# A hybrid encoder step on eight cores: VectorE joins the last own blocks of the mixing, first weight blocks come in halves, solved blocks are gathered earlier

## The chip, the cores and the metric

The kernel runs on the 8 cores of one Trainium2 chip. Every core computes a 128-token part of a 1024-token prompt, with all tokens that its part depends on, and one decode sample of 16 tokens. The metric is the device time of the slowest core in microseconds (us). Engines: PE is TensorE, DVE is VectorE, ACT is ScalarE, POOL is GpSimd, SP is SyncE, which here only issues DMAs.

## The reference, cut to what matters

One layer: a gated feed-forward half step, then a combined projection whose columns feed a sparse attention and a gated delta rule, a gated merge of both branches, a second feed-forward half step and a norm.

```python
x = x + 0.5 * swiglu(rms_norm(x, w['ffn1_norm']), ...)
h = rms_norm(x, w['mix_norm'])
(qa, ka, va, qi, ki, wi, qb, kb, vb, zb, bb, ab, gate_a, gate_b) = split_columns(h @ w['w_in'])
oa = dsa_prompt(qa, qi, wi, ka, va, ki)                  # scores, top-k of the keys, softmax over them
...
xpad = jnp.concatenate([conv_state, xc], axis=1)         # xc: qb, kb, vb side by side
yc = xpad[:, 0:t] * conv_w[0]
for j in range(1, CONV_W):                               # CONV_W = 4 taps
    yc = yc + xpad[:, j:j + t] * conv_w[j]
yc = jax.nn.silu(yc)
...
lower = jnp.where(strict, (k_beta @ k.T) * decay, 0.0)   # per head and chunk
sol = triangular_solve(eye + lower, rhs, lower=True, unit_diagonal=True)
...
merged = jax.nn.sigmoid(gate_a) * ya + jax.nn.sigmoid(gate_b) * yb
x = x + merged @ w['w_out']
x = x + 0.5 * swiglu(rms_norm(x, w['ffn2_norm']), ...)
```

## The kernel before

The program is a row of stages, each with its own buffers and one program per engine, with a barrier between them. On core 1 they are: the first feed-forward for all tokens (to about 777 us), small projections (names with `ps_`, to 848), own projections (`po_`, to 873), scores of the sparse attention (`sc_`, to 886), selection of keys and mixing projections (`sp_`, to 1052), attention (`at_`, to 1100), gated delta rule (`dl_`, to 1277), merge and second feed-forward (`mf_`, to the end).

A weight block is 128 columns of the combined projection, 512 KB, held as 8 slices (k) of 128 by 128. It is used in two parts: ACT casts the loaded block to a rounded high part (`w_hi`), a second engine subtracts the high part from the block and writes the low part (`w_lo`), and PE multiplies hidden states with both. `three_passes` (L216 on) does so for all tokens, `side_by_side` (L231) for the own 144 tokens, with two planes of the result next to each other in PSUM that have to be added later. This last step is called joining here.

*Own projections* (`project_own`, L817). SP loads blocks in turn, three ahead (L163); ACT casts (L849), DVE subtracts (L892), PE multiplies (L239), DVE joins (L885 to L886). Between its first casts and block 3, ACT keeps turned keys (L861 to L864). PE waits for the low part of a whole block before its first product.

*Selection and mixing* (`select_and_project`, L1032). The order of the blocks is a written-out table: in each of 8 rounds one block of key and value channels for all tokens (kv) and two own blocks, then four own blocks (16 to 19). The four last blocks of the table are left to the delta part, where they are called early blocks -4 to -1. The kv block goes through a causal convolution of four taps: ACT copies it from PSUM into `padded` (L1135 to L1137), multiplies taps (L1156, L1157), POOL adds the three products (L1245), ACT takes silu and, for key channels, squares (L1168, L1171); PE sums squares with a vector of ones (L1388, L1396), ACT copies the sums (L1175, L1222). POOL subtracts the low parts of kv blocks 1 to 7, DVE those of kv block 0 and of all own blocks (both L1096). An own block is copied by ACT from PSUM to `parts` (L1164) and the two halves are added there by POOL (L1259), which is its join. DVE searches the largest 256 scores of every prompt row in the meantime, eight at a time (L1290, L1295), and 68 for the sample rows (16 partitions); at the end it scales the marked scores (L1346) and adds the plane (L1349). In rounds 4 to 6 DVE also runs the convolution of the own queries: tap 0 as 8 multiplications (L1312), taps 1 to 3 as 8 multiply-adds each (L1315); two taps in round 4 (0 and 1). ACT takes their silu (L1218) and the squares (L1220) as its last work before the sums. SP waits with the load of a block until the low part of the block three places ahead of it is done.

*Delta part* (`delta`, L1781). For each of 9 tiles of tokens, PE makes rows (L1935) and products of keys, DVE takes gaps (L2161), ACT their exponentials (L2368, L2373), DVE the lower triangular block (`lower`, L2211), ACT stores it to memory (`lower_d`, L2396), SP gathers it in small blocks (`to_blocks`, L1874, four DMAs each), POOL inverts these (`solve`, L2508 to L2515), SP stores and loads the solved blocks (L1880, L1890), DVE expands them (L2227), and PE runs the recurrent step (L1984). In the beginning PE also multiplies the four early blocks (loaded by SP at L163, cast at L2428, subtracted at L193), and POOL gathers the own hidden states (L2526). DVE's first work of the stage are two planes of numbers (`dl_bar`, L2305) and two copies of triangles (L2308), written into constant buffers that later steps read.

## Time and profile before

| | us |
|---|---|
| three runs | 1462.64, 1463.05, 1587.62 |
| median | 1463.05 |
| the profiled execution | 1461.32 |
| its span on the slowest core (core 1) | 1459.5 |
| spans of the eight cores | 1452.8 to 1459.5 |
| PE busy (93% of the span) | 1359.9 |
| DVE, ACT, POOL busy | 916.1, 488.7, 259.5 |

Of the execution's own time, 1.8 us lie around the span. A row of a timeline gives the start of a group of like instructions, the time from the group's start to its end, the engine, the line, the operation with output and inputs, the number of instructions, and in brackets how long the engine stood idle before it and what released it. A name at an engine with a q (SPq, ACTq) is a DMA issue on that engine's queue: its time is that of issuing, not of the transfer.

### The profile page before, as it was taken

What the parts mean: (1) busy time and instruction counts of PE and PEld (TensorE: products, weight loads), DVE (VectorE), ACT (ScalarE), POOL (GpSimd) and SP (SyncE); (2) the same over time, 40 slices, a digit from 0 to 9 for tenths busy, and PEclk for the clock granted to TensorE, in tenths of its full rate; (3) what the DMA queues carried; (4) which work ended last, traced back from release to release, by engine and by line L of the source; (5) the groups of instructions that cost most, each with busy time, mean ns of one, the idle gap of its engine ahead of it and who ended that gap; (6) DMA issues with size and microseconds to landing.
All of it is one profiled execution on the core that took longest, in us unless ns stands there. A gap on an engine that the chain in (4) does not pass through costs nothing. (4 is left out here: it accounts for less than half of the span.)

```text
span 1459.5 us, 22262 instructions; the slowest of 8 cores (1452.8 to 1459.5 us)
## 1 busy us (share of the span) xinstructions
PE 1359.9 (93%) x8519; PEld 1264.6 (87%) x8519; DVE 916.1 (63%) x1612; ACT 488.7 (33%) x870; POOL 259.5 (18%) x436
## 2 busy tenths in 40 slices
PE   5999999999999999999999978998796798889997
PEld 5999999999999999999997867998676788889996
DVE  5455555555555555555545546899544687688876
ACT  5411121111111111111114334776563223356655
POOL 0000000000000000000001001777504676313220
PEclk9999999999999999999999999999898899999999
DMA  6211111111111111111001043222204212257773
GB/s 205 88 44 44 44 44 44 44 44 44 44 44 44 44 44 44 45 54 64 27 1 63 1 153 101 78 87 87 66 2 127 85 27 55 84 186 247 250 250 117
DMA packets 55354, 115.53 MB, mean 79 GB/s; under 512 B 19385, under 2 KB 25529, under 8 KB 54994
## 3 DMA queue, kind: packets, MB, share of 16 engines
q1 hardware_dynamic: 53666, 110.51, 23.3%
q10 hardware_dynamic: 1440, 2.43, 0.4%
q8 instruction: 68, 1.11, 0.3%
q0 software_dynamic: 144, 1.18, 0.3%
q14 instruction: 36, 0.29, 0.1%
HBM read 108.63 MB, written 5.46 MB: 78 GB/s over the span
## 5 line engine op out<-in xcount | busy, mean ns | idle before, releaser
L226 PE MATMUL ffn_p_gate<-ffn_hT,ffn_g_hi 128*128 128x352 f32 (+1 forms) x1056 | 252.8, 323 | 3.0 <-DVE ffn_hT L359 3.0
L226 PE MATMUL ffn_p_up<-ffn_hT,ffn_u_hi 128*128 128x352 f32 (+1 forms) x1056 | 251.4, 321 | 0.0
L587 DVE TENSOR_TENSOR ffn_prod<-ffn_silu,ffn_p_up 128x352 f32<-128x352 f32 (+1 forms) x66 | 34.0, 515 | 297.6 <-ACT ffn_silu L511 297.6
L226 PEld LDWEIGHTS ffn_p_gate<-ffn_hT,ffn_g_hi 128*128 128x128 f32 x1056 | 184.1, 189 | 6.7 <-DVE ffn_hT L359 3.7
L226 PEld LDWEIGHTS ffn_p_up<-ffn_hT,ffn_u_hi 128*128 128x128 f32 x1056 | 182.5, 188 | 0.1
L579 DVE SCALAR_TENSOR_TENSOR o_x<-ffn_p_down,o_x 128x512 f32<-128x512 f32 x280 | 179.6, 684 | 0.7
L226 PE MATMUL ffn_p_gate<-ffn_hT,ffn_g_lo 128*128 128x352 f32 (+1 forms) x528 | 169.8, 322 | 0.0
L226 PE MATMUL ffn_p_up<-ffn_hT,ffn_u_lo 128*128 128x352 f32 (+1 forms) x528 | 169.2, 320 | 0.0
L511 ACT ACTIVATE ffn_silu<-ffn_p_gate 128x352 f32<-128x352 f32 (+1 forms) x66 | 30.4, 461 | 388.7 <-PE ffn_p_up L226 388.7
L763 POOL MEMSET mx_small<- 128x12 f32 x1 | 0.1, 108 | 776.7 <-POOLq L124 776.7
L226 PE MATMUL ffn_p_down<-o_d_hi,o_a_hi 128*128 128x512 f32 x320 | 126.6, 396 | 0.0
L226 PE MATMUL ffn_p_down<-o_d_lo,o_a_hi 128*128 128x512 f32 x320 | 126.6, 396 | 0.0
L226 PE MATMUL ffn_p_down<-o_d_hi,o_a_lo 128*128 128x512 f32 x320 | 126.3, 395 | 0.0
L226 PEld LDWEIGHTS ffn_p_gate<-ffn_hT,ffn_g_lo 128*128 128x128 f32 x528 | 99.7, 189 | 0.0
L226 PEld LDWEIGHTS ffn_p_up<-ffn_hT,ffn_u_lo 128*128 128x128 f32 x528 | 99.3, 188 | 0.0
L226 PE MATMUL sp_p_kv<-h_hT,sp_w_hi 128*128 128x352 f32 (+1 forms) x384 | 93.5, 327 | 5.7 <-DVE sp_w_lo L1096 4.7
L249 PE MATMUL mf_p<-mf_h_hl,ea_w_hi 128*128 128x288 f32 x352 | 91.6, 341 | 1.1 <-DVE mf_h_hl L2748 1.1
L193 DVE TENSOR_TENSOR ea_w_lo<-ea_raw,ea_w_hi 128x1024 fp32r<-128x1024 f32 x60 | 79.6, 1329 | 15.9 <-ACT ea_w_hi L2657 10.2
L504 ACT CAST o_d_hi<-ffn_raw_d 128x1024 fp32r<-128x1024 f32 x22 | 23.1, 1051 | 173.9 <-PE ffn_p_down L689 173.9
L249 PE MATMUL mf_p<-mf_h_hl,ea_w_lo 128*128 128x144 f32 x352 | 76.6, 238 | 0.0
L226 PEld LDWEIGHTS sp_p_kv<-h_hT,sp_w_hi 128*128 128x128 f32 x384 | 67.4, 192 | 6.5 <-DVE sp_w_lo L1096 5.2
L226 PEld LDWEIGHTS ffn_p_down<-o_d_hi,o_a_lo 128*128 128x128 f32 x320 | 60.1, 188 | 14.5
(425 smaller groups left out, 2904.5 us busy)
## 6 DMA issues: line engine op xcount, KB each, us to landing
ea_raw<-in_w_last SPq DMA_DIRECT2D x60, 512.0 KB, 5.0
qk_w_mix<-in_w_mix SPq DMA_DIRECT2D x34, 512.0 KB, 4.0
ffn_raw_g<-in_ffn_gate SPq DMA_DIRECT2D x22, 512.0 KB, 6.0
ffn_raw_u<-in_ffn_up SPq DMA_DIRECT2D x22, 512.0 KB, 6.8
ffn_raw_d<-in_ffn_down SPq DMA_DIRECT2D x22, 512.0 KB, 5.0
mf_raw_d<-in_ffn_down SPq DMA_DIRECT2D x44, 256.0 KB, 5.5
o_x<-in_x SPq DMA_DIRECT2D x7, 512.0 KB, 12.2
lower_d<-dl_low ACTq DMA_DIRECT2D x9, 256.0 KB, 2.1
```

Of the source, the lines that this page charges most:

```text
L193: pool_or_vector.tensor_tensor(self.w_lo[:, b % self.slots], early.raw[:, b % early.slots], self.w_hi[:, b % self.slots].bitcast(F32), ALU ...
L226: mm = nc.tensor.matmul(out, stationary(k)[a], moving(k)[b], start=(start and at == 0 and i == 0), stop=(stop and 3 * at + i == n - 1))
L249: mm = nc.tensor.matmul(bank[:, 0:n], part, moving[:, 0:n], start=(start and i == 0), stop=(stop and i == 1))
L504: nc.scalar.copy(d_hi[:, n % 2], raw_d[:]).then_inc(dn_hi, 1)
L511: nc.scalar.activation(silu[:, u % 2, 0:width(g)], p_gate[u % 2][:, 0:width(g)], ACT.Silu).then_inc(silu_done, 1)
L579: nc.vector.scalar_tensor_tensor(out=xs, in0=bank[0:rows(t), :], scalar=0.5, in1=xs, op0=ALU.mult, op1=ALU.add).then_inc(added, 1)
L587: nc.vector.tensor_tensor(prod[:, u % 2, 0:width(g)], silu[:, u % 2, 0:width(g)], p_up[u % 2][:, 0:width(g)], ALU.mult).then_inc(prod_done, 1)
L763: nc.gpsimd.memset(small[:, NTP, :], 0.0).then_inc(cleared, 1)
```

## The change

There are four parts. In the own projections and at the start of the mixing, the first weight block is loaded (in the own projections), cast and subtracted in two halves of four slices, and PE begins with the first half. In the mixing, own blocks 14 to 19 are joined by DVE straight from PSUM with a reduction, with neither ACT's copy nor POOL's add; tap 0 of the query convolution goes from DVE to ACT (8 multiplications in round 3, so that DVE has taps 1, 2 and 3 in rounds 4, 5 and 6); the order of the last instructions on ACT, POOL and DVE changes with that. In the delta part SP issues the gather of the first tile's lower blocks between the early loads, ahead of the masks, the sample's state and the gain, and DVE writes its planes after the first lower block. The subtraction of the halves on DVE and the start of the mixing have the same form as the lines shown for ACT and PE in the own projections; `JOINED` is `LAST - 2`, which is 14. The diff, cut to its core:

```diff
+    def load_in_halves(self, eng, b, first_in):
+        half = KD // 2
+        eng.dma_start(self.raw[:, b % self.slots, 0:half], self.blocks_d[b][:, 0:half]).then_inc(first_in, 16)
+        eng.dma_start(self.raw[:, b % self.slots, half:KD], self.blocks_d[b][:, half:KD]).then_inc(self.loaded[b % self.slots], 16)
...
-def side_by_side(nc, out, stationary, moving, ks):
+def side_by_side(nc, out, stationary, moving, ks, of=None):
...
@@ project_own, ACT @@
+                if n == 0:
+                    act.wait_ge(first_in, 16)
+                    nc.scalar.copy(w_hi[:, 0, HALF[0]], raw[:, 0, HALF[0]]).then_inc(first_hi, 1)
+                    weights.wait(act, n)
+                    nc.scalar.copy(w_hi[:, 0, HALF[1]], raw[:, 0, HALF[1]]).then_inc(w_split_hi, 1)
+                    return
@@ project_own, PE @@
+                if n == 0:
+                    pe.wait_ge(first_lo, 1)
+                    side_by_side(nc, p_out[0][:, :, 0:NOWN], lambda k: (w_hi[:, 0, k, :], w_lo[:, 0, k, :]),
+                                 lambda k: hT[:, :, k, own], range(KD // 2), range(KD))
                 pe.wait_ge(w_split_lo, n + 1)
...
@@ select_and_project, ACT @@
+                if i == NKV - 5:
+                    act.wait_ge(own_added, HB)
+                    act.wait_ge(q_state, 1)
+                    for h in range(HB):
+                        for a, b, w in ((0, 0, P), (P, Q_RUN, SEQ_S)):
+                            nc.scalar.activation(convq[:, h, a:a + w], q_padded[:, h, b:b + w], ACT.Copy,
+                                                 scale=taps[:, h, 0:1]).then_inc(q_first, 1)
                 silu_and_square(i)
...
-            keep_own(2 * i)
             multiply(i, 1)
             split(n + 2)
-            keep_own(2 * i + 1)
             multiply(i, 2)
+            act.wait_ge(q_conv, ADDS * 2 * HB)
+            nc.scalar.activation(convq[:, :, 0:NOWN], convq[:, :, 0:NOWN], ACT.Silu).then_inc(q_silu, 1)
             multiply(i, 3)
-            for j in range(LAST, NOWN_BLOCKS):
...
+            silu_and_square(i)
+            act.wait_ge(q_silu, 1)
+            nc.scalar.activation(q_square, convq[:, :, 0:NOWN], ACT.Square).then_inc(q_squared, 1)
@@ select_and_project, POOL @@
-                    if i == NKV - 1:
-                        add_own(LAST - 3 + j)
...
-            for j in range(LAST + 1, NOWN_BLOCKS):
-                add_own(j)
@@ select_and_project, DVE @@
-            taps_beside = {NKV - 4: (0, 1), NKV - 3: (2,), NKV - 2: (3,)}
+            taps_beside = {NKV - 4: (1,), NKV - 3: (2,), NKV - 2: (3,)}
...
-            for j in range(LAST, LAST + 3):
-                split(j)
+            def join_own(j):
+                dve.wait_ge(own_done, j + 1)
+                nc.vector.tensor_reduce(gates[:, j - 2 * HB], p_own[j % 3][:, :, 0:NOWN].rearrange("p a t -> p t a"), AX.X,
+                                        ALU.add).then_inc(own_joined, 1)
...
-            for j in range(LAST + 3, NOWN_BLOCKS):
-                split(j)
-
+            for j in range(JOINED, NOWN_BLOCKS - 2):
+                split(j + 2)
+                join_own(j)
             find(sample, 1)
             nc.vector.memset(best[0:SEQ_S, 1, TOPK_S % 8:8], FILL)
             dve.drain()
             take(sample, 1)
+            for j in range(NOWN_BLOCKS - 2, NOWN_BLOCKS):
+                join_own(j)
@@ select_and_project, PE @@
-                if j >= 3:
+                if j >= 3 + JOINED:
+                    pe.wait_ge(own_joined, j - 2 - JOINED)
+                elif j >= 3:
                     pe.wait_ge(own_copied, j - 2)
@@ delta, SP @@
+            for b in range(-LEFT, 2 - LEFT):
+                early.load(sp, b)
+            to_blocks(0)
+            for b in range(2 - LEFT, early.slots - LEFT):
+                early.load(sp, b)
             sp.dma_start(masks[:], masks_in).then_inc(masks_kept, 16)
             sp.dma_start(S_s[:], state_in_d.rearrange("h k v -> k h v")).then_inc(state_in, 16)
             sp.dma_start(gain[:], delta_norm.rearrange("(p a) -> p a", a=1)).then_inc(gain_in, 16)
-            early.load(sp, -LEFT)
-            for b in range(1 - LEFT, early.slots - LEFT):
-                early.load(sp, b)
-            to_blocks(0)
@@ delta, DVE @@
                 lower(m)
+                if m == 0:
+                    planes()
```

`planes()` holds the four instructions of L2305 and L2308 unchanged.

What stands on POOL at the end of the mixing, before: convolution adds (`lt_convT`), adds of own blocks (`tk_gates` from `sp_parts`) and two copies into the tail.

```order
L1240 COPY mx_tail<-sp_padded 128x3
L1245 TENSOR_TENSOR lt_convT<-lt_convT,sp_products 128x1040
L1259 TENSOR_TENSOR tk_gates<-sp_parts 128x144
L1245 TENSOR_TENSOR lt_convT<-lt_convT,sp_products 128x1040
L1259 TENSOR_TENSOR tk_gates<-sp_parts 128x144
L1245 TENSOR_TENSOR lt_convT<-lt_convT,sp_products 128x1040
L1259 TENSOR_TENSOR tk_gates<-sp_parts 128x144
L1276 COPY mx_tail<-sp_q_padded 128x4x3
L1277 COPY mx_tail<-sp_q_padded 128x4x3
L1259 TENSOR_TENSOR tk_gates<-sp_parts 128x144 x3
```

And now:

```order
L1267 COPY sp_padded<-sp_state 128x3
L1271 COPY mx_tail<-sp_padded 128x3
L1272 COPY mx_tail<-sp_padded 128x3
L1277 TENSOR_TENSOR lt_convT<-lt_convT,sp_products 128x1040 x3
L1306 COPY mx_tail<-sp_q_padded 128x4x3
L1307 COPY mx_tail<-sp_q_padded 128x4x3
```

The six adds of own blocks 14 to 19 are gone; the three convolution adds of the last round follow one another.

What stands on DVE there, before: subtractions of own blocks 16 to 18, one search of the sample's scores (`sp_best`, `qk_scores` with 16 partitions), the subtraction of block 19, the last search.

```order
L1096 TENSOR_TENSOR sp_w_lo<-qk_w_mix,sp_w_hi 128x1024 x3
L1290 MAX sp_best<-qk_scores 16x8
L1295 MATCH_REPLACE qk_scores<-sp_best,qk_scores 16x280
L1096 TENSOR_TENSOR sp_w_lo<-qk_w_mix,sp_w_hi 128x1024
L1290 MAX sp_best<-qk_scores 16x8
L1342 MEMSET sp_best 16x4
L1295 MATCH_REPLACE qk_scores<-sp_best,qk_scores 16x280
```

And now:

```order
L1318 MAX sp_best<-qk_scores 16x8
L1323 MATCH_REPLACE qk_scores<-sp_best,qk_scores 16x280
L1126 TENSOR_TENSOR sp_w_lo<-qk_w_mix,sp_w_hi 128x1024
L1366 TENSOR_REDUCE tk_gates<-sp_p_own 128x144
L1126 TENSOR_TENSOR sp_w_lo<-qk_w_mix,sp_w_hi 128x1024
L1366 TENSOR_REDUCE tk_gates<-sp_p_own 128x144
L1126 TENSOR_TENSOR sp_w_lo<-qk_w_mix,sp_w_hi 128x1024
L1366 TENSOR_REDUCE tk_gates<-sp_p_own 128x144
L1126 TENSOR_TENSOR sp_w_lo<-qk_w_mix,sp_w_hi 128x1024
L1366 TENSOR_REDUCE tk_gates<-sp_p_own 128x144
L1318 MAX sp_best<-qk_scores 16x8
L1376 MEMSET sp_best 16x4
```

The search has moved ahead of the subtraction of block 16, a join (`tk_gates` from `sp_p_own`) follows each subtraction, for the block two places ahead, and the joins of blocks 18 and 19 follow behind these rows.

What stands on SP at the start of the delta part, before: masks, the sample's state, the gain, the four early blocks (`ea_raw`), the gathers of the first two tiles (`dl_solved` from `lower_d`, four DMAs each).

```order
L1893 DMA dl_masks<-in_constants 128x384
L1894 DMA ea_S_s<-in_state_delta 128x4x128
L1895 DMA dl_gain<-in_delta_norm 128x1
L163 DMA ea_raw<-in_w_mix 128x1024 x4
L1874 DMA dl_solved<-lower_d 8x16x16 x8
```

And now:

```order
L163 DMA ea_raw<-in_w_mix 128x1024 x2
L1920 DMA dl_solved<-lower_d 8x16x16 x4
L163 DMA ea_raw<-in_w_mix 128x1024 x2
L1944 DMA dl_masks<-in_constants 128x384
L1945 DMA ea_S_s<-in_state_delta 128x4x128
L1946 DMA dl_gain<-in_delta_norm 128x1
L1920 DMA dl_solved<-lower_d 8x16x16 x4
```

The first gather has moved past two early blocks, the masks, the state and the gain; these are now issued behind the gather's wait for the first store.

## Rows read from the trace of the kernel before

**Rows 1.** Timeline, core 1, own projections: start, us, engine, line, operation [idle <-releaser].

```profile
854.69 1.04 ACT L849 CAST po_w_hi<-qk_w_mix 128x1024 fp32r<-128x1024 f32 x1 [7.14 <-DMA qk_w_mix<-in_w_mix]
855.92 1.05 ACT L849 CAST po_w_hi<-qk_w_mix 128x1024 fp32r<-128x1024 f32 x1 [0.19 <-DMA qk_w_mix<-in_w_mix]
...
864.40 1.05 ACT L849 CAST po_w_hi<-qk_w_mix 128x1024 fp32r<-128x1024 f32 x1 [1.90 <-DMA qk_w_mix<-in_w_mix]
...
855.76 3.69 DVE L892 TENSOR_TENSOR po_w_lo<-qk_w_mix,po_w_hi 128x1024 fp32r<-128x1024 f32 x3 [8.87 <-ACT po_w_hi L849]
...
857.04 0.61 PE L239 MATMUL po_p_out<-h_hT,po_w_hi 128*128 128x288 f32 x1 [6.38 <-DVE po_w_lo L892]
```

**Rows 2.** Lines by form, core 1: out<-in xcount | busy us, mean ns | idle.

```profile
L2663 ACT CAST mf_d_hi<-mf_raw_d 128x512 fp32r<-128x512 f32 x44 | 26.7, 616 | 12.8 <-PE mf_p L249 8.2 <-DMA mf_raw_d<-in_ffn_down 4.4
...
L239 PE MATMUL sp_p_own<-h_hT,sp_w_hi 128*128 128x288 f32 x128 | 35.9, 359 | 5.7 <-DVE sp_w_lo L1096 4.2 <-ACT sp_parts L1164 1.5
...
L2614 DVE TENSOR_TENSOR mf_d_lo<-mf_raw_d,mf_d_hi 128x512 fp32r<-128x512 f32 x22 | 14.5, 687 | 3.1 <-ACT mf_d_hi L2663 2.7
```

**Rows 3.** Timeline of core 1, start and first rounds of the mixing, PE and DVE.

```profile
888.89 0.95 PE L226 MATMUL sp_p_kv<-h_hT,sp_w_hi 128*128 128x352 f32 x2 [4.70 <-DVE sp_w_lo L1096]
...
931.03 1.74 DVE L1096 TENSOR_TENSOR sp_w_lo<-qk_w_mix,sp_w_hi 128x1024 fp32r<-128x1024 f32 x1 [1.66 <-ACT sp_w_hi L1127]
```

**Rows 4.** Timeline of core 1, mixing, DVE and POOL around tap 0.

```profile
989.96 4.16 DVE L1312 TENSOR_SCALAR lt_convq<-sp_q_padded,sp_taps 128x128 f32<-128x128 f32 x8
...
1007.82 2.36 DVE L1096 TENSOR_TENSOR sp_w_lo<-qk_w_mix,sp_w_hi 128x1024 fp32r<-128x1024 f32 x2 [0.50 <-issue]
...
990.81 2.41 POOL L1096 TENSOR_TENSOR sp_w_lo<-qk_w_mix,sp_w_hi 128x1024 fp32r<-128x1024 f32 x1
...
1005.54 2.37 POOL L1096 TENSOR_TENSOR sp_w_lo<-qk_w_mix,sp_w_hi 128x1024 fp32r<-128x1024 f32 x1
```

**Rows 5.** Timeline of core 1, tail of the mixing, POOL, DVE, ACT.

```profile
1035.16 2.42 POOL L1245 TENSOR_TENSOR lt_convT<-lt_convT,sp_products 128x1040 f32<-128x1040 f32 x1 [3.57 <-ACT sp_products L1157]
1037.53 1.48 POOL L1259 TENSOR_TENSOR tk_gates<-sp_parts 128x144 f32<-128x144 f32 x1
...
1036.05 2.61 DVE L1096 TENSOR_TENSOR sp_w_lo<-qk_w_mix,sp_w_hi 128x1024 fp32r<-128x1024 f32 x1 [0.33 <-ACT sp_w_hi L1127]
...
1039.82 2.60 DVE L1346 TENSOR_SCALAR qk_scores<-qk_scores 128x1024 f32<-128x1024 f32 x2
1042.51 3.24 DVE L1349 TENSOR_TENSOR qk_scores<-qk_scores,sp_padded 128x1024 f32<-128x1024 f32 x1
...
1044.70 1.07 ACT L1168 ACTIVATE lt_convT<-lt_convT 128x1040 f32<-128x1040 f32 x1 [1.94 <-POOL lt_convT L1245]
...
1047.91 0.68 ACT L1220 ACTIVATE sp_products<-lt_convq 128x576 f32<-128x576 f32 x1
1051.36 0.17 ACT L1222 COPY mx_sums<-sp_p_sum 128x4 f32<-128x4 f32 x1 [2.77 <-PE sp_p_sum L1397]
```

**Rows 6.** Timeline of core 1, start of the delta part, by engine.

```profile
1101.23 2.08 PE L1935 MATMUL dl_front<-const,dl_g_cols 128*128 128x128 f32 x8 [0.45 <-POOL dl_g_cols L2486]
...
1103.98 0.68 DVE L2161 TENSOR_TENSOR dl_gap<-dl_front,mx_cum 128x512 f32<-128x512 f32 x1
...
1107.27 0.33 ACTq L2396 DMA_DIRECT2D lower_d<-dl_low  x1
...
1115.56 4.52 SPq L1874 DMA_DIRECT2D dl_solved<-lower_d  x8
...
1118.77 0.12 POOL L2508 MEMSET dl_solved<- 32x16 f32 x1 [8.13 <-DMA dl_solved<-lower_d]
...
1125.03 0.45 DVE L2311 TENSOR_REDUCE tk_gates<-dl_p_z 128x144 f32<-128x288 f32 x1
...
1136.58 1.83 PE L1984 MATMUL dl_p_z<-dl_Y,dl_low 128*128 128x128 f32 x7 [7.07 <-DVE dl_Y L2227]
```

**Rows 7.** The page's part 6: KB each, median us from issue to landing.

```profile
lower_d<-dl_low ACTq DMA_DIRECT2D x9, 256.0 KB, 2.1
```

More of the change, by code:

```diff
@@ L237, in side_by_side @@
         passes = [(hi, slice(0, 2)), (lo, slice(0, 1))]
-        for i, (part, planes) in enumerate(reversed(passes) if at == last else passes):
-            mm = nc.tensor.matmul(out[:, planes], part, both[:, planes], start=(at == 0 and i == 0),
-                                  stop=(at == last and i == 1))
+        for i, (part, planes) in enumerate(reversed(passes) if k == of[-1] else passes):
+            mm = nc.tensor.matmul(out[:, planes], part, both[:, planes], start=(k == of[0] and i == 0),
+                                  stop=(k == of[-1] and i == 1))
     return mm
@@ L1124, in split @@
                 weights.wait(act, Q_BLOCKS + n)
+                if n == 0:
+                    for half, done in zip(HALF, (first_hi, w_split_hi)):
+                        nc.scalar.copy(w_hi[:, 0, half], raw[:, Q_BLOCKS % RAW, half]).then_inc(done, 1)
+                    return
                 if n >= HI:
@@ L1306, in convolve_queries @@
                 dve.wait_ge(q_state, 1)
-                steps = 2 * HB * j
+                steps = 2 * HB * (j - 1)
                 for h in range(HB):
```

72 lines of the change are left out of this document (43 added, 29 removed).

## Prediction

> **What bounds the kernel now.** The profile was read in this order: the page's busy row, which has PE at work for nearly all of the span, so that an edit on another engine pays only where PE stands still; then the timeline of the slowest core in each of the four stages that the change touches, engine by engine, asking at each start of PE (or, in the gated delta part, of POOL) what released it. PE stands still in four places that the change touches.
>
> The own projections: ACT waits 7.14 us for the first weight block and casts it at 854.69, DVE subtracts at 855.76, PE starts at 857.04 after 6.38 us of idleness [rows 1]. The reader is to see a chain DMA, cast, subtract, PE, with every link a whole block long. The start of the mixing is the same chain without the DMA: PE begins at 888.89, after 4.70 us in which DVE's subtraction came last [rows 3]. The tail of the mixing: its last act is ACT's copy of the sums at 1051.36, which waits for PE's sums, these for the query's square, and this stands on ACT behind a silu that waited 1.94 us for POOL's last convolution add; POOL puts own-block adds, as the one of 1.48 us at 1037.53, between the convolution adds [rows 5]. The delta part: PE's step 0 waits 7.07 us before 1136.58 for what POOL's solve delivers; POOL could start to solve only at 1118.77, 8.13 us idle, since the first store of a lower block, issued at 1107.27, let SP gather only at 1115.56 [rows 6].
>
> **The change part by part.** The sum is made against the profiled execution, 1461.32 us with a span of 1459.5; the median of three runs is 1463.05, 1.7 above it, and the forecast is that median less the sum. Durations are of core 1.
>
> *Own projections, first block in halves.* A cast of half a block takes 0.62 us (a whole one 1.04), a subtraction of half a block on DVE 0.69 (three whole ones 3.69) [rows 1, 2]. If the first half lands no earlier than the whole block did, PE may start at 854.69 + 0.62 + 0.69 = 856.0, 1.0 earlier. Blocks land some 1.2 us apart (ACT's second cast waits for its DMA until 855.92), so a half may land 0.6 to 0.8 earlier, which makes 1.8. One more issue on SP's queue (0.33 us for one on ACT's [rows 6]) puts blocks 1 and 2 back by as much; block 1 is wanted on PE a whole block after the first, so this is hidden, and costs 0.3 if it is not. Not all of it flows through: block 4's cast waited 1.90 us for its own load [rows 1], which is issued when an earlier low part is done. I take 1.0, between 0.3 and 1.7.
>
> *Mixing, first block in halves.* The block is in SBUF already, and 1.04 + 1.23 becomes 0.62 + 0.69 ahead of PE: 1.0, between 0.3 and 1.2, since the second half's cast runs beside the first half's subtraction. It is kept: DVE still waits 1.66 us for ACT's cast at 931.03 [rows 3], so what sets the pace until there is PE and the casts behind it, and all of it moves.
>
> *Tap 0 from DVE to ACT.* Eight DVE instructions of 4.16 us go, eight of ACT come, in a stretch where ACT waits for others. They are not worth 4.16: POOL's split of a block runs from 990.81 to 993.22, inside them, and the next DVE subtraction that PE needs began at 1007.82, when another such split of POOL, from 1005.54, came to its end at 1007.91 [rows 4]. Without tap 0, tap 1 stands in its place before the same split and ends about where tap 0 ended, at 994.1; what is saved is a tap's own time without the wait, under 2 us, and it brings that DVE subtraction to 1006 or so, into the second split, where it waits as before. So I take 0, with 0 and 4.2 as bounds (below nothing would need a longer ACT chain, and ACT waits there). The Trainium skill, page "SBUF — State Buffer", section "Who interferes with whom", says that VectorE and GpSimd share one port pair, locked for the whole instruction, when VectorE reads two inputs from SBUF. DVE's start at 1007.82 beside the end of POOL's split agrees; by that rule this part gives nothing, by busy time alone 4.16.
>
> *Mixing tail.* Six ACT copies and six POOL adds go; six reductions on DVE come, 0.45 each by the same shape in the delta part [rows 6], 2.7 in all, in gaps where DVE waited for casts. The chain that ends the stage is then: POOL's add 1035.16 to 1037.58; DVE's subtraction of block 19, spread over 2.61 from 1036.05, slips in until 1038.66; two adds of 2.4 to 1043.5; silu 1.07 to 1044.6; the query's square 0.68 to 1045.3 (its silu comes earlier now); PE's sums 2.77 to 1048.1, against 1051.36 [rows 5]: 3.3. Late next is DVE: block 19 on PE takes about 2.2 (128 products in 35.9 us, 8 to a block [rows 2]) after 1038.66, its join ends at 1041.3, the two final scalings take 2.60, the addition of the plane at most 3.24: 1047.1, covered by 1 us. And DVE's last small search but one now stands ahead of block 16's subtraction, so the last load is issued about 1.2 later; of that up to 1.2 may come back as PE's wait. Range 2.0 to 4.8.
>
> *Delta start.* DVE's four planes stood ahead of the first gap, which began at 1103.98, while PE's rows for it were done at 1101.23 + 2.08 = 1103.31; now they stand behind the first lower block, so its store is issued 0.65 earlier, at 1106.6 [rows 6]. Its landing took 8.3 us (1107.27 to 1115.56), with four early blocks of 512 KB in the queues; the median store took 2.1 [rows 7]. Only two of the four are ahead of it now: bounds 8.3 and 2.1, and I take 3.5, near the lower, as two blocks issued from 1100.1 on should be mostly through. So SP gathers at 1110.1, and with the same 3.21 from there to POOL the solve starts at 1113.3, 5.5 earlier; the 17.8 us from solve to step 0 (1118.77 to 1136.58) are POOL and small DMAs and stay. Step 0 comes at 1131.1. Range 1 to 7. The two later blocks, masks and state follow the gather from about 1112 on; the early gate blocks on PE that need them must end before 1131, and if they don't, late next is PE itself (rival d).
>
> Sum: 1.0 + 1.0 + 0 + 3.3 + 5.5 = 10.8; the low ends make 3.6, the high ends 18.9. Forecast 1463.05 - 10.8 = 1452.2 us, 0.7% faster.
>
> **The rivals.**
> (a) *Tap 0 pays.* If POOL's splits fall elsewhere in the new order (their place depends on adds that DVE locks out), DVE's chain moves by up to 4.2 and PE's waits for low parts behind it shrink. For it: PE waits there for DVE. Against: the two splits [rows 4]. Time 1452.2 - 4.2 = 1448.0.
> (b) *The store lands as late as before.* If its 8.3 us are not the early blocks' doing but the first store's own (POOL's gather of hT stays ahead of it), the delta part gives only 0.65. For it: half of the queued bytes stay. Against: the median of 2.1. Time 1452.2 + 4.9 = 1457.1. The Trainium skill, page "DMA: Bandwidth & Descriptors", section "Issuing engines are not separate DMA queues", says that transfers of all issuers run on the same engines and interleave. The store at four times its median while SP's blocks are under way agrees; by that rule the store gains as the bytes ahead of it go, by a fixed price of the first store it does not.
> (c) *The tail ends on DVE.* Joins and the postponed subtraction delay the last load and with it block 19 and the scalings; the gain is 1 in place of 3.3: 1454.5. The same time within 2 us has the case that the halves bring nothing because they land together.
> (d) *SP's queue is blocked,* the other side. The last two early blocks now stand behind SP's wait for the first store. From an issue near 1112 they must land, be cast, subtracted and multiplied (1.04 + 1.23 + 2.2 = 4.5) before step 0: this decides from a landing at 1126.6 on and eats the whole sum at 1137.4, 25 us after the issue, where the store's 8.3 was long; at 30 us the time is 1468. Against it: after 1116 little else is queued.
>
> **How the numbers follow.** Forecast 0.50 (own range 1449 to 1455), (a) 0.16, (b) 0.17, (c) 0.13, (d) 0.04. The range reaches to (a) and (b), 1445 to 1458.5, and leaves out the ends met together and (d). What a measurement of this kernel can tell from no change is about 2%, 29 us; no case but the far end of (d) gets near it, so within 2% has 0.98 and each side 0.01.
>
> **What would show it.** Right: PE's first block of the own projections starts about 1 us earlier against the stage's first DMA issue, that of the mixing 1 us earlier against ACT's first cast; DVE's subtraction near 1007 still begins at the end of POOL's split; ACT's copy of the sums comes some 3 us nearer to PE's last kv block; POOL's first solve starts 13 us after the delta part begins (18.7 before) and step 0 some 31 us after it (36.5). Wrong: the solve at 17 us or later (b), PE idle ahead of its early gate blocks (d), DVE's plane addition as the last act of the mixing (c), or time that comes back as a new wait in the stages after, which nothing here touches.

## The result and the profile after

The changed kernel takes 1453.45 us at the median (1452.43 to 1454.37, four runs), the kernel before 1462.85; the ratio is 0.9938, with an interval of 0.9926 to 0.9950. That is 9.4 us or 0.6% by the medians, 9.1 by the ratio (7.3 to 10.8 by its interval), against 10.8 forecast; the time lies inside the range. Ratios leave out executions in which other things disturbed a die, and where too few are left for one, only the times inside the profile are told.

A change of this size, spread over four stages, is best read stage by stage. The same marks were taken from the timelines of all eight cores, in every profile; the medians of the cores, in us:

| from, to | before | after | gain | forecast |
|---|---|---|---|---|
| own projections: first weight load to the scores' first load | 24.4 | 23.4 | 1.0 | 1.0 |
| mixing: first DMA issue to PE's first block | 2.38 | 1.42 | 0.96 | 1.0 |
| mixing: PE's first block to ACT's copy of the sums | 162.1 | 158.5 | 3.6 | 3.3 |
| delta part: begin to POOL's first solve | 17.5 | 12.9 | 4.6 | 5.5 |
| delta part: begin to the merge's first load | 175.1 | 171.4 | 3.7 | 5.5 |

Attention, and the merge with the second feed-forward, which the change does not touch, took 47.8 and 182.2 before, 47.4 and 182.2 after. The stages make 9.3, and the whole 9.4.

The rows of after are those of core 1, as before. The own projections; they answer to [rows 1]:

```profile
849.75 0.62 ACT L858 CAST po_w_hi<-qk_w_mix 128x512 fp32r<-128x512 f32 x1 [5.46 <-DMA qk_w_mix<-in_w_mix]
...
850.40 0.69 DVE L907 TENSOR_TENSOR po_w_lo<-qk_w_mix,po_w_hi 128x512 fp32r<-128x512 f32 x1 [6.76 <-ACT po_w_hi L858]
...
851.15 0.40 PE L244 MATMUL po_p_out<-h_hT,po_w_hi 128*128 128x288 f32 x1 [3.74 <-DVE po_w_lo L907]
```
ACT and DVE now work on 512 elements per partition, 0.62 and 0.69 us, as the half blocks of [rows 2] said, and PE's wait falls from 6.38 to 3.74.

The start of the mixing, tap 1 on DVE with POOL's splits (its subtractions of low parts) beside it, and PE's wait for own block 12; they answer to [rows 3, 4]:

```profile
882.33 0.59 PE L231 MATMUL sp_p_kv<-h_hT,sp_w_hi 128*128 128x352 f32 x2 [3.74 <-DVE sp_w_lo L1349]
...
983.20 4.42 DVE L1343 SCALAR_TENSOR_TENSOR lt_convq<-sp_q_padded,sp_taps,lt_convq 128x128 f32<-128x128 f32 x8
...
999.33 4.12 DVE L1126 TENSOR_TENSOR sp_w_lo<-qk_w_mix,sp_w_hi 128x1024 fp32r<-128x1024 f32 x2
...
984.10 2.41 POOL L1126 TENSOR_TENSOR sp_w_lo<-qk_w_mix,sp_w_hi 128x1024 fp32r<-128x1024 f32 x1
...
998.89 2.34 POOL L1126 TENSOR_TENSOR sp_w_lo<-qk_w_mix,sp_w_hi 128x1024 fp32r<-128x1024 f32 x1
...
1002.37 0.61 PE L244 MATMUL sp_p_own<-h_hT,sp_w_hi 128*128 128x288 f32 x1 [4.09 <-DVE sp_w_lo L1126]
```
The first row has PE's 3.74 of waiting where 4.70 stood. The other five are what to look at: tap 1, whose eight instructions take 1.71 us when POOL is quiet (rows of u_tap below), has taken tap 0's place and takes 4.42, across POOL's split of 984.10 to 986.51. DVE's next two subtractions are issued at 999.33, inside POOL's split of 998.89 to 1001.23, and take 4.12 instead of the 2.36 they took when they began at its end. PE waits 4.09 us for them, nearly as long as in the kernel before:

```profile
1009.10 0.61 PE L239 MATMUL sp_p_own<-h_hT,sp_w_hi 128*128 128x288 f32 x1 [4.17 <-DVE sp_w_lo L1096]
```

The tail of the mixing, which answers to [rows 5]:

```profile
1027.38 8.30 POOL L1277 TENSOR_TENSOR lt_convT<-lt_convT,sp_products 128x1040 f32<-128x1040 f32 x3 [2.59 <-ACT sp_products L1191]
...
1028.27 2.62 DVE L1126 TENSOR_TENSOR sp_w_lo<-qk_w_mix,sp_w_hi 128x1024 fp32r<-128x1024 f32 x1 [0.59 <-ACT sp_w_hi L1161]
...
1033.58 2.86 DVE L1382 TENSOR_SCALAR qk_scores<-qk_scores 128x1024 f32<-128x1024 f32 x2
1036.51 1.23 DVE L1385 TENSOR_TENSOR qk_scores<-qk_scores,sp_padded 128x1024 f32<-128x1024 f32 x1
...
1035.71 1.07 ACT L1202 ACTIVATE lt_convT<-lt_convT 128x1040 f32<-128x1040 f32 x1 [4.41 <-POOL lt_convT L1277]
1036.68 0.67 ACT L1252 ACTIVATE sp_products<-lt_convq 128x576 f32<-128x576 f32 x1
1040.13 0.17 ACT L1254 COPY mx_sums<-sp_p_sum 128x4 f32<-128x4 f32 x1 [2.78 <-PE sp_p_sum L1443]
...
1037.40 0.59 PE L1442 MATMUL sp_p_sum<-const,sp_products 128*128 128x1 f32 x2 [4.24 <-ACT sp_products L1252]
```
POOL's three adds now follow one another in 8.30 us, with DVE's subtraction of block 19 (2.62) between them; silu and the query's square follow at once, and the copy of the sums stands 157.8 us after PE's first block (1040.13 less 882.33) where it stood at 162.5. DVE's plane addition ends at 1037.74, 2.4 us before the sums: DVE is next to be late, but not yet late. By the medians of the cores the three adds take 8.30 us from end to end where they took 9.51, and from the last silu to the sums ACT takes 4.28 where it took 6.67: of the 3.6, 1.2 come from POOL's adds in a row and 2.4 from the query's square, which no longer waits.

The start of the delta part, which answers to [rows 6]:

```profile
1091.93 0.69 DVE L2208 TENSOR_TENSOR dl_gap<-dl_front,mx_cum 128x512 f32<-128x512 f32 x1 [1.38 <-PE dl_front L1982]
...
1095.11 0.35 DVE L2353 TENSOR_SCALAR dl_bar<-const 128x128 f32<-128x128 f32 x2
1095.37 0.48 DVE L2356 COPY dl_p_o<-const 128x128 f32<-128x128 f32 x2
...
1095.22 0.33 ACTq L2447 DMA_DIRECT2D lower_d<-dl_low  x1
...
1088.69 0.82 SPq L163 DMA_DIRECT2D ea_raw<-in_w_mix  x2
1098.14 1.77 SPq L1920 DMA_DIRECT2D dl_solved<-lower_d  x4
...
1103.05 0.12 POOL L2559 MEMSET dl_solved<- 32x16 f32 x1 [4.63 <-DMA dl_solved<-lower_d]
...
1120.91 2.05 PE L2031 MATMUL dl_p_z<-dl_Y,dl_low 128*128 128x128 f32 x8 [7.77 <-DVE dl_Y L2274]
```
The store is issued 6.53 us after the part's begin (7.17 before), SP's gather 2.92 after the store (8.29 before), POOL's solve 4.91 after the gather (3.21 before), step 0 17.86 after the solve (17.81 before). The gather is issued 9.45 us after the begin on this core, where 10.0 was forecast, and what follows it gave more than that back.

The slowest core is now core 7, with 1452.6 us, and core 1, the slowest before, is at 1443.0. The windows view, whose third last column is the granted clock, says most of why. Core 1 in the middle of the mixing:

```profile
core 1: us, PE busy (x) PEld busy (x) DVE busy (x) ACT busy (x) POOL busy (x), PEclk, DMA share, GB/s
916.00:956.00 40.00, 40.00 (x285) 39.89 (x284) 36.37 (x43) 27.22 (x48) 25.39 (x21) 1.00 0.31 93
956.00:996.00 40.00, 39.04 (x266) 38.79 (x265) 38.32 (x44) 30.04 (x57) 31.16 (x21) 1.00 0.26 80
```
And core 7:

```profile
core 7: us, PE busy (x) PEld busy (x) DVE busy (x) ACT busy (x) POOL busy (x), PEclk, DMA share, GB/s
920.00:960.00 40.00, 40.00 (x278) 39.89 (x277) 34.82 (x43) 24.80 (x47) 26.49 (x24) 0.96 0.27 83
960.00:1000.00 40.00, 39.08 (x257) 38.83 (x256) 37.09 (x40) 29.32 (x56) 26.93 (x19) 0.96 0.28 90
```
Core 7 was granted 0.96 of the full 2.4 GHz there, by estimate 3.2 us of these 80, and its mixing took 163.0, 4.5 more than the median. That is one execution's clock and no part of the change; medians over the cores are the better witness.

### The profile page after: what moved, and what is told of

Same layout as the page of the kernel before. It is cut to its first block and busy times, and to the rows that moved or that the text cites. A ratio compares the mean times of both kernels' runs of the same rounds, so it can differ in the third digit from the quotient of the medians.

```text
span 1452.6 us, 22255 instructions; the slowest of 8 cores (1441.6 to 1452.6 us)
## 1 busy us (share of the span) xinstructions
PE 1362.9 (94%) x8519; PEld 1266.1 (87%) x8519; DVE 915.7 (63%) x1612; ACT 487.8 (34%) x874; POOL 252.4 (17%) x430
## 5 line engine op out<-in xcount | busy, mean ns | idle before, releaser
L231 PE MATMUL sp_p_kv<-h_hT,sp_w_hi 128*128 128x352 f32 (+1 forms) x384 | 96.8, 336 | 4.7 <-DVE sp_w_lo L1349 3.7
```

Source lines behind the costliest of these rows:

```text
L231: mm = nc.tensor.matmul(out, stationary(k)[a], moving(k)[b], start=(start and at == 0 and i == 0), stop=(stop and 3 * at + i == n - 1))
```

## The experiments

All kernels below are the changed kernel with one edit (`both` has two), and were timed against the kernel before. Medians of the eight cores: own projections ("own"), mixing from PE's first block to the sums ("mixing"), landing of the first lower block's store, that is from its issue to the gather's ("landing"), gather's issue to POOL's solve ("gather"), begin of the delta part to the solve ("solve at"), the whole delta part ("delta"). In d_none and both SP's first issue of the part is the gather, and the begin is counted from POOL's gather of the hidden states, which stands 1.02 us behind the begin in all the others.

| kernel | own | mixing | landing | gather | solve at | delta | ratio to before (interval) |
|---|---|---|---|---|---|---|---|
| before | 24.43 | 162.14 | 6.99 | 3.16 | 17.51 | 175.09 | |
| changed | 23.42 | 158.52 | 2.93 | 3.50 | 12.93 | 171.40 | 0.9938 (0.9926 to 0.9950) |
| u_delta | 22.98 | 159.51 | 7.04 | 3.17 | 17.70 | 175.16 | 0.9973 (0.9962 to 0.9984) |
| d_all4 | 23.17 | 158.69 | 6.57 | 3.90 | 16.79 | 173.86 | 0.9960 (0.9944 to 0.9976) |
| d_none | 23.42 | 157.88 | 2.01 | 4.10 | 12.53 | 170.86 | 0.9942 (0.9927 to 0.9958) |
| d_hold | 23.33 | 158.18 | 3.54 | 3.63 | 13.72 | 171.83 | 0.9948 (0.9931 to 0.9966) |
| d_store2 | 23.62 | 158.87 | 3.84 | 3.84 | 13.83 | 171.43 | 0.9955 (0.9941 to 0.9970) |
| u_tap | 23.26 | 158.63 | 3.14 | 3.33 | 13.03 | 170.88 | 0.9940 (0.9919 to 0.9961) |
| u_join | 23.33 | 161.92 | 3.80 | 3.80 | 14.32 | 171.54 | 0.9985 (0.9955 to 1.0016) |
| u_halves | 23.45 | 158.67 | 3.26 | 3.68 | 13.36 | 171.79 | |
| u_po | 24.11 | 158.77 | 3.47 | 3.78 | 13.89 | 172.47 | 0.9937 (0.9913 to 0.9961) |
| es2 | 23.07 | 158.26 | 3.28 | 4.01 | 13.85 | 171.44 | 0.9941 (0.9923 to 0.9959) |
| es3 | 23.18 | 156.40 | 3.38 | 3.79 | 13.30 | 172.31 | 0.9944 (0.9927 to 0.9961) |
| both | 22.97 | 156.61 | 2.02 | 3.31 | 11.88 | 170.89 | 0.9903 (0.9856 to 0.9950) |

Kernels that leave a stage alone show how far its median moves by itself: 157.9 to 159.5 in the mixing, 170.9 to 172.5 in the delta part, 23.0 to 23.6 in the own projections with halves.

**u_delta: the delta part's start as before.**

```diff
-            for b in range(-LEFT, 2 - LEFT):
-                early.load(sp, b)
-            to_blocks(0)
-            for b in range(2 - LEFT, early.slots - LEFT):
-                early.load(sp, b)
             sp.dma_start(masks[:], masks_in).then_inc(masks_kept, 16)
...
+            for b in range(-LEFT, early.slots - LEFT):
+                early.load(sp, b)
+            to_blocks(0)
...
+            planes()
             for m in range(AHEAD):
```

> The changed kernel with the delta part's start as before (masks, state and gain first, four early blocks, then both gathers; DVE's planes first). If the delta part's gain is the early gather's, POOL's first solve starts 17.5 us after the part begins again (12.9 in the changed kernel, medians of the cores) and the time is 3.7 to 4.6 longer than the changed kernel's 1453.5: 1457 to 1458. Rival, that the shorter part was chance of the clock: solve moves, but the time stays within 1 us of 1453.5.

Solve at 17.7 and delta part at 175.2, both as before; the time is 5.1 us above the changed kernel by the ratios (0.0035 of 1463). So the gain of this part is real, by the stage 3.7 us and by the time 5 with a wide interval; the rival of a lucky clock falls. The edit undoes SP's order and DVE's planes together. The planes alone were not tried; the store's issue, 7.16 us after the begin here and 6.53 in the changed kernel, shows the 0.65 that was forecast for them.

**d_none and d_all4: how many early blocks stand ahead of the gather.** With two in the changed kernel, these make a series of none, two and four.

```diff
@@ d_none @@
-            for b in range(-LEFT, 2 - LEFT):
-                early.load(sp, b)
             to_blocks(0)
-            for b in range(2 - LEFT, early.slots - LEFT):
+            for b in range(-LEFT, early.slots - LEFT):
                 early.load(sp, b)
@@ d_all4 @@
-            for b in range(-LEFT, 2 - LEFT):
+            for b in range(-LEFT, early.slots - LEFT):
                 early.load(sp, b)
             to_blocks(0)
-            for b in range(2 - LEFT, early.slots - LEFT):
-                early.load(sp, b)
```

> The changed kernel with all four early blocks issued behind the gather of the first tile, none ahead of it. Third point of the series none, two, four blocks ahead (landing of the first store 2.9 us with two, 5 to 7.4 with four). If bytes queued ahead set the landing, it is 2.1 to 2.6 with none, gather at 8.7 to 9.1, solve at 11.9 to 12.4. Gate blocks start on PE near 19 in place of 14 to 16 and end before step 0 near 29.5: time 1452.5 to 1453.5. Rival, that the store has a floor near 2.9 from POOL's gather of the hidden states: gather stays at 9.4 and the time grows by what the later gate blocks cost, 1454 to 1456.

> The changed kernel, but all four early blocks are issued ahead of the gather's wait; masks, state and gain stay behind it. If the store lands late because of the bytes queued ahead of it, its landing (2.9 us from issue to gather in the changed kernel, 6.3 to 8.3 before) goes back to 5 to 6, gather at 11.5 to 12.5 and solve at 15 to 16 after the part's start; time 1455.5 to 1456.5. Rival, that only SP's order and the masks mattered: gather stays at 9.5, solve at 12.9 or earlier, time 1453.5.

The store and the gather on core 1, with none:

```profile
1098.38 0.33 ACTq L2445 DMA_DIRECT2D lower_d<-dl_low  x1
...
1100.40 1.76 SPq L1920 DMA_DIRECT2D dl_solved<-lower_d  x4
```
And with four:

```profile
1102.06 0.33 ACTq L2445 DMA_DIRECT2D lower_d<-dl_low  x1
...
1109.07 1.77 SPq L1920 DMA_DIRECT2D dl_solved<-lower_d  x4
```
From the store's issue to the gather's are 2.02 us with none and 7.01 with four; over the cores 2.00 to 2.18 with none, 2.66 to 3.91 with two, 4.96 to 7.46 with four (median 6.57, where 5 to 6 was expected). Loads queued ahead set the landing, and the rival (a price of the first store itself) falls: with POOL's gather alone ahead of it (1152 KB, landing 5.5 us after its issue, about when the store is issued) the first store takes 2.0, close to the 2.1 of [rows 7].

With none, the gate blocks come late: they are on PE from 22.6 us after the part's begin (expected near 19, and 15.0 in the changed kernel), and step 0 waits for them, until 32.2 instead of 30.7. Yet the part is no longer, 170.9. What makes up for it stands in step 0's first round, from PE's first products to DVE's first update of `dl_Y`. The last row of each of the two fences is a window, whose third last column is the granted clock. In the changed kernel (core 1; its PE row stands above, with 7.77 us of waiting):

```profile
1125.89 0.87 DVE L2293 TENSOR_TENSOR dl_Y<-dl_Y,dl_p_yx 128x256 f32<-128x256 f32 x2 [2.40 <-PE dl_p_yx L2042]
...
1120.90:1122.90 2.00, 1.99 (x9) 2.00 (x10) 0.88 (x2) 0.00 (x0) 1.57 (x6) 0.50 0.90 371
```
And in d_none:

```profile
1123.94 1.13 PE L2029 MATMUL dl_p_z<-dl_Y,dl_low 128*128 128x128 f32 x8 [1.24 <-DVE dl_Y L2272]
...
1126.88 0.87 DVE L2291 TENSOR_TENSOR dl_Y<-dl_Y,dl_p_yx 128x256 f32<-128x256 f32 x2 [1.28 <-PE dl_p_yx L2040]
...
1123.90:1125.90 2.00, 1.96 (x18) 1.99 (x18) 1.34 (x3) 0.00 (x0) 1.54 (x6) 1.00 0.05 18
```
PE comes out of 7.77 us of waiting at a granted clock of 0.50, which is 1.2 GHz, and the round takes 4.98 us; in d_none it was busy with gate blocks until 1.24 us before, runs at the full clock, and the round takes 2.94. So it is on every core: 2.94 at a clock of 1.00 on the 16 cores of d_none and both, where PE had waited 1.2 us; 4.3 to 5.5 at 0.50 to 0.67 on those of the other twelve kernels, after 3.0 to 9.7. The part follows this first update, not the start of step 0: the update comes 35.1 us after the begin with none, 36.0 with two, 38.0 with four, 40.2 before, and from it to the part's end are 134.7 to 135.5 in all four.

**d_hold and d_store2: what makes the gather uneven.** POOL's solve starts 2.8 to 5.2 us after the gather's issue, from core to core, in the changed kernel.

```diff
@@ d_hold, SP @@
             to_blocks(0)
+            sp.wait_ge(blocks_in[0], 64)
@@ d_store2, ACT @@
                 act.wait_ge(low_ready, m + 1)
+                if m == 1:
+                    act.wait_ge(blocks_in[0], 64)
```

> The changed kernel, but the two later early blocks, masks, state and gain are issued only when the first gather has landed. In the changed kernel POOL starts 2.8 to 5.2 us after the first gather's issue, unevenly over the cores. If that spread is the 512 KB blocks issued right behind the gather, it becomes 2.7 to 3.2 on every core, solve at 12.4 at the median and below 13 at most, and up to 2 us come back on the slowest core (1452 to 1453); the gate blocks on PE start some 3 us later and cost nothing, as they end before step 0. Rival, that the spread is the gather's own: it stays at 2.8 to 5.2. Other rival: step 0 then waits for the gate blocks, and the time is 1 to 3 longer.

> The changed kernel, but ACT sends the second lower block only when the first gather has landed. In the changed kernel the first gather lands 2.8 to 5.2 us after its issue, and holding the early blocks back did not change that. If the 256 KB of the second store, issued 2 us behind it, are what slows some cores, the spread becomes 2.7 to 3.1, solve at 12.3 on every core, time up to 2 us less on the slowest core: 1451.5 to 1453. Rival, that the spread is the gather's own small pieces, or POOL's gather of the hidden states: solve stays at 12.3 to 15 and the time at 1453.5.

With the two later early blocks, masks, state and gain held back until the gather had landed, it took 3.1 to 4.4; with the second store held back, 2.75 to 5.2. The first range is narrower, but its median, 3.63, is no lower than the changed kernel's 3.50, and neither kernel is faster. Neither explanation holds alone; both held back at once was not tried, and what else remains (the gather's own small pieces, POOL's gather of the hidden states, the other cores) was not separated.

**u_tap: tap 0 back on DVE.** The eight ACT instructions go, and DVE has taps 0 and 1 in one round; the excerpt shows the table alone.

```diff
-            taps_beside = {NKV - 4: (1,), NKV - 3: (2,), NKV - 2: (3,)}
+            taps_beside = {NKV - 4: (0, 1), NKV - 3: (2,), NKV - 2: (3,)}
```

> The changed kernel with tap 0 of the query convolution back on DVE. By the prediction tap 0 is worth nothing, since tap 1 takes its place in front of POOL's split and DVE's next subtraction waits for POOL's last one: the mixing from PE's first block to the sums stays at 158.5 within 0.5, time 1453.5. Rival: DVE's 4.2 us are on the path and the mixing takes up to 162.7, time 1457.7.

DVE and POOL on core 1:

```profile
988.09 6.33 DVE L1333 TENSOR_SCALAR lt_convq<-sp_q_padded,sp_taps 128x128 f32<-128x128 f32 x8
994.34 1.71 DVE L1336 SCALAR_TENSOR_TENSOR lt_convq<-sp_q_padded,sp_taps,lt_convq 128x128 f32<-128x128 f32 x8
...
1007.77 2.86 DVE L1126 TENSOR_TENSOR sp_w_lo<-qk_w_mix,sp_w_hi 128x1024 fp32r<-128x1024 f32 x2
...
991.32 2.40 POOL L1126 TENSOR_TENSOR sp_w_lo<-qk_w_mix,sp_w_hi 128x1024 fp32r<-128x1024 f32 x1
...
1006.06 2.36 POOL L1126 TENSOR_TENSOR sp_w_lo<-qk_w_mix,sp_w_hi 128x1024 fp32r<-128x1024 f32 x1
```
Tap 0 takes 6.33 across the end of a POOL add (until 990.45) and POOL's split, and tap 1 behind it 1.71; with tap 0 gone, tap 1 took 4.42. The subtraction at 1007.77 again begins inside POOL's next split and ends when it may. The mixing takes 158.6 against 158.5: the move is worth nothing, as forecast.

**u_join: the joins of blocks 14 to 19 on ACT and POOL as before.**

```diff
             split(n + 1)
+            keep_own(2 * i)
             multiply(i, 1)
             split(n + 2)
+            keep_own(2 * i + 1)
...
                     nc.gpsimd.tensor_tensor(convT[:, i, 0:TOK], convT[:, i, 0:TOK], product, ALU.add).then_inc(conv_done, 1)
+                    if i == NKV - 1:
+                        add_own(LAST - 3 + j)
...
-            for j in range(JOINED, NOWN_BLOCKS - 2):
-                split(j + 2)
-                join_own(j)
```

> The changed kernel with the joins of own blocks 14 to 19 on ACT and POOL as before, tap 0 staying on ACT. If the joins are what shortened the tail, the mixing from PE's first block to the sums is 162.0 again (158.5 in the changed kernel) and the time 1457. Rival, that part of it came from the freed query convolution on DVE: 160 to 161, time 1455 to 1456.

The tail on core 1, PE's sums and ACT's last silu:

```profile
1047.52 0.59 PE L1447 MATMUL sp_p_sum<-const,sp_products 128*128 128x1 f32 x2 [6.80 <-ACT sp_products L1260]
...
1043.57 1.07 ACT L1201 ACTIVATE lt_convT<-lt_convT 128x1040 f32<-128x1040 f32 x1 [1.94 <-POOL lt_convT L1285]
```
PE waits 6.80 us for the query's square, as before (6.81), where it waited 4.24 in the changed kernel. The mixing is 161.9: the joins, with the order on ACT, POOL and DVE that goes with them and that the edit undoes too, are worth 3.4 and all of the tail's gain, the freed tap 0.2 at most. The median of the ten executions is 1457.95, as expected; one of 1475.77 among them widens the interval of the ratio.

**u_halves and u_po: first blocks whole again**, in both stages or in the own projections alone. The edit puts one load, one cast, one subtraction and one wait where two stand.

```diff
-                if n == 0:
-                    weights.load_in_halves(sp, n, first_in)
-                else:
-                    weights.load(sp, n)
+                weights.load(sp, n)
```

> The changed kernel with the first block of the own projections and of the mixing loaded, cast and subtracted whole again. By the prediction 1.0 us comes back in each: the own projections from first issue to the scores take 24.4 at the median of the cores (23.0 to 23.4 with halves), the mixing's PE starts 2.38 us after the stage's first issue (1.42), time 1455.5. Rival for the first: what PE gains at the start is lost again before the stage's end, as later blocks keep to their loads; then the stage stays at 23.4 and the time is 1454.5.

> The changed kernel with the first block of the own projections whole again, the mixing's in halves. Without halves the stage took 24.4 us from first issue to the scores at the median of the cores in the kernel before and 23.45 with both parts undone; with halves 23.0 to 23.4 in eight kernels. If the halves are worth 1.0 in this stage, it takes 24.0 to 24.4 here and the time is 1454.5; rival, that they are worth next to nothing since later blocks give it back: 23.4 to 23.6, time 1453.5.

PE's first block of the mixing comes 2.38 us after the stage's first issue without halves and 1.42 with, on every core within 0.01, and from that block to the sums are 158.7 without the mixing's halves (u_halves) and 158.8 with (u_po): that gain is settled, and it flows through. In the own projections the three kernels with whole blocks (the one before and these two) have 24.43, 23.45 and 24.11, a mean of 24.0; the eleven with halves have 22.97 to 23.62, a mean of 23.25. So 0.7, less sure than the rest, while PE's start moved by 1.9 (7.50 to 5.62 us after the first load). Where the rest goes is seen in windows of 2 us from PE's first block on. Core 0 of the changed kernel:

```profile
core 0: us, PE busy (x) PEld busy (x) DVE busy (x) ACT busy (x) POOL busy (x), PEclk, DMA share, GB/s
855.60:857.60 2.00, 1.97 (x15) 1.97 (x16) 0.63 (x1) 0.84 (x1) 0.00 (x0) 0.93 0.31 125
857.60:859.60 2.00, 1.07 (x5) 0.75 (x5) 1.73 (x2) 1.79 (x4) 0.00 (x0) 0.50 0.55 125
...
861.60:863.60 2.00, 2.00 (x10) 2.00 (x10) 0.19 (x1) 1.74 (x3) 0.00 (x0) 0.50 0.75 254
863.60:865.60 2.00, 2.00 (x15) 1.86 (x14) 1.94 (x3) 1.03 (x1) 0.00 (x0) 0.86 1.00 408
```
And of u_po:

```profile
855.20:857.20 2.00, 2.00 (x9) 2.00 (x10) 1.22 (x1) 0.97 (x2) 0.00 (x0) 0.50 0.68 156
...
859.20:861.20 2.00, 2.00 (x11) 2.00 (x10) 0.91 (x2) 1.96 (x4) 0.00 (x0) 0.50 0.83 281
861.20:863.20 2.00, 2.00 (x17) 2.00 (x15) 1.53 (x2) 1.09 (x2) 0.00 (x0) 0.84 0.93 258
```
With halves PE's first 2 us are at a granted clock of 0.93, near the full 2.4 GHz, and the stretch at 0.50, which is 1.2 GHz, comes behind them; with the whole block PE starts at 0.50 and leaves it in the fourth window. On this core the early start does not shorten the slow stretch, it only stands ahead of it. The second window has PE at work for 1.07 of 2 us: it waits 0.93 for block 1, whose cast waited for its load.

The cores of all kernels together, 24 with a whole first block and 88 with halves, show both losses (means). PE's start moves by 1.8 us, from 7.5 to 5.7. With the whole block PE never waits between the stage's first and last product, and over its first 12 us it is granted 0.78 of the full clock. With halves it waits 0.65 us for DVE's low parts of the second half or of a later block, and is granted 0.74, which is 0.46 us of full clock less. That is 1.1 of the 1.8 and leaves 0.7. The time of the kernel is too coarse to show it: u_po has 0.9937, the changed kernel 0.9938.

**es2 and es3: the wait that tap 0 did not reach.** If PE's 4.1 us ahead of block 12 are a lever, DVE must subtract blocks 12 and 13 ahead of its last searches of that round, and the blocks after them likewise.

```diff
@@ es2 @@
+                if i in later:
+                    select(PER + (i < PER) - later[i])
+                    split(2 * i + 2)
+                    split(2 * i + 3)
+                    select(later[i])
@@ es3, sixth and seventh round and behind them @@
+                    select(turns - 2)
+                    split(2 * i + 2)
+                    split(2 * i + 3)
+                    select(2)
...
+                    select(turns - 1)
+                    split(2 * i + 2)
+                    split(2 * i + 3)
+                    split(2 * i + 4)
+                    select(1)
...
+            split(JOINED + 3)
+            join_own(JOINED)
+            join_own(JOINED + 1)
```

> The changed kernel, with DVE's two subtractions of the sixth round (own blocks 12 and 13) moved ahead of its last two searches and the sample's, and those of the seventh (14 and 15) ahead of its last search. PE waits 4.1 us for block 12 in the changed kernel. If that wait is on the path, it goes, and the stage ends when DVE does: DVE's plane addition ends 2.4 us before the sums there, so the gain is 2 to 3 us, the mixing 155.5 to 156.5, time 1451. Rival, that the subtractions now meet POOL's convolution adds and hold both up: gain 0 to 1, time 1453, with POOL's adds of the sixth round some 2.4 us later.

> As es2, but own block 16 is subtracted right behind blocks 14 and 15, ahead of the last search and the last tap, and block 17 ahead of the joins. In es2 PE's wait for block 12 was gone and came back as 5.0 us for block 16 and later loads. If that wait is on the path, PE's sums come earlier and the stage ends with DVE, whose plane addition ends 155.4 to 155.8 us after PE's first block in both kernels: the mixing to the sums at 156 to 157 (158.5 changed, 158.3 es2), time 1452. Rival, that DVE's work alone sets the end and grows by new waits for the port against POOL's adds: 158 to 159, 1453.5.

In es2 the wait for block 12 is gone, and a wait of 5.0 us for block 16 has come: 158.3, nothing gained, and the time, expected at 1451, is a ratio of 0.9941. On core 1:

```profile
1030.57 0.61 PE L244 MATMUL sp_p_own<-h_hT,sp_w_hi 128*128 128x288 f32 x1 [5.02 <-DVE sp_w_lo L1126]
```
In es3 the waits of PE for own blocks in that stretch are, on core 1:

```profile
1018.43 0.40 PE L244 MATMUL sp_p_own<-h_hT,sp_w_hi 128*128 128x288 f32 x1 [0.91 <-DVE sp_w_lo L1126]
1028.38 0.37 PE L244 MATMUL sp_p_own<-h_hT,sp_w_hi 128*128 128x288 f32 x1 [3.80 <-DVE tk_gates L1383]
```
Block 12 is not waited for, block 14 is by 0.91, and block 17 by 3.80 for a join; the mixing takes 156.4, 2.1 us less. By the total time es3, expected at 1452 and measured at 1454.42 (ratio 0.9944), can't be told from the changed kernel.

**both: es3 and d_none together.**

> The changed kernel with the order of DVE's subtractions of es3 in the mixing and the order of SP of d_none in the delta part. If the two stage gains hold and add up, the mixing to the sums takes 156.4 (158.5 in the changed kernel), the delta part 170.9 (171.4), and the time is 2 to 2.7 below the changed kernel's 1453.5: 1451, ratio to the kernel before 0.992. Rival, that what one stage gains is lost in the spread of the cores, as es3's time of 1454.4 hints: 1453.5 to 1454.5, ratio 0.994.

The two stages keep their gains, 156.6 and 170.9. The ratio of 0.9903 has a wide interval, 0.9856 to 0.9950, which still holds the changed kernel's 0.9938: in part of the executions of either kernel cores 6 and 7 were granted 0.95 to 0.96 of the clock. With like compared with like, the medians are 1449.74 (five executions) against 1461.76 for the kernel before (four), a ratio of 0.992, and with the two cores lower 1462.81 (six) against 1476.05 (seven), 0.991. Either is 2.9 us or more below 0.9938, where the stages make 2 to 3; no interval goes with this comparison, so the gain over the changed kernel is shown by the stages and not by the time.

## Why the prediction was nearly right, step by step

*Own projections, 1.0 forecast, 0.7 by all kernels together.* PE's start moved by 1.9, more than the 1.8 of the upper bound, since the first half landed earlier than the whole block had. The forecast let the later blocks' loads eat the difference, and that is half of it: PE now waits for low parts behind its start, 0.65 us in the mean, though the delay of blocks 1 and 2 was called hidden. The other half the sum did not have: PE's granted clock over its first 12 us falls from 0.78 to 0.74, 0.46 us of full clock. That the total came out near 1.0 is in part luck.

*Start of the mixing, 1.0 forecast, 0.96 measured*, on every core, and it flows through to the sums, as u_halves beside u_po shows.

*Tap 0, 0 forecast, 0.1 measured (u_tap).* The step held in its mechanism too: tap 1 stands before the same split of POOL and takes 4.42, and the next subtraction ends no earlier relative to PE. The Trainium skill, page "SBUF — State Buffer", section "Who interferes with whom", has whichever of VectorE and GpSimd comes first hold the shared pair for the whole instruction. The rows agree: tap 1, with two inputs from SBUF, takes 4.42 instead of 1.71 when a POOL split of 2.4 lies across it. Rival (a) falls.

*Tail, 3.3 forecast, 3.4 to 3.6 measured (u_join).* The chain came out as worked out: adds of POOL in a row with one subtraction let in, silu, square, sums. DVE was to be covered by 1 us and was by 2.4; the plane's addition took 1.23 beside a POOL that had nothing more to do, not the 3.24 I had taken at most. Rival (c) falls.

*Delta part, 5.5 forecast, 4.6 at the solve and 3.7 in the whole part.* The mechanism held (the store lands sooner as the bytes ahead of it go), the size did not, in three terms. The landing was read from core 1, whose 8.29 us were, with core 7's 8.30, the longest of the eight; the median before was 7.0, and it went to 2.9, a gain of 4.1 where 4.8 was taken (8.3 to 3.5). The gather, "the same 3.21", took 3.5 at the median and 4.9 on core 1; the cause stays open. And the start of step 0, which I let stand for the whole part, isn't what the rest follows: d_none has it 1.5 us later at the same length of the part, since PE then runs step 0's first round at the full clock. Step 0 itself came at 30.7 us after the begin, near the 31 forecast. From solve to the part's end another 0.9 went, of which 0.4 had gone by the first update of step 0 (40.2 to 36.0, a gain of 4.2); the other half is within what the part moves by itself.

The early loads being behind the gather (rival d) cost nothing: with two blocks behind, the first gate block is on PE at 15.0 us after the part's begin (19.7 before). The Trainium skill, page "DMA: Bandwidth & Descriptors", section "Issuing engines are not separate DMA queues", has transfers of all issuers share the engines and interleave; the series of 2.0, 2.9 and 6.6 us of landing with none, two and four blocks of SP's ahead of a store of ACT's agrees, and rival (b) falls.

## What to carry to other kernels

When a DMA on the path is slow, count what is queued ahead of it, from any engine: here four blocks of 512 KB ahead of a 256 KB store made its landing 6.6 us instead of 2.0, and a new order of issues (with the planes) was worth as much as six copies and six adds taken away. Instructions taken off an engine are worth what the next instruction there can start earlier, and if that one stands before the same lock the answer is nothing. Read a term that is a single duration from all cores and not from the slowest one, where it was here among the extremes (8.29 us, median 7.0). And when PE is to start out of a wait, look at the granted clock of its first products: here a start 1.5 us later, out of a shorter wait, lost nothing.

## What the runs showed of the hardware that was not expected

The four planes on DVE, which took from 1100.15 to 1103.34 in the kernel before while POOL added and cleared buffers beside them, took 0.35 and 0.48 us, 0.74 in all, behind the first lower block (rows of the delta part above): the same four instructions were four times longer next to POOL's; that POOL is the cause was not tried alone. On core 0 PE's first 2 us of the own projections ran at a granted clock of 0.93 in the changed kernel and 0.50 in u_po; PE had stood idle for 2.3 us ahead of them with halves and for 4.9 with the whole block. The idle time just ahead does not decide it alone: on core 3 of d_none PE began at 0.50 after 1.9 us.
